# Rotating the S5 states back on GpSimd, beside VectorE's scans of the next chunk

### What is the reference?

```python
def s5_mixer(u, lam_re, lam_im, log_dt, b_re, b_im, c_re, c_im, d):
    ...
    mag = jnp.exp(lr * dt)
    ar = mag * jnp.cos(li * dt)
    ai = mag * jnp.sin(li * dt)
    ...
    _, _, xr, xi = lax.associative_scan(_complex_linear_combine, (a_r, a_i, bu_r, bu_i), axis=1)
    y = jnp.einsum('blgp,gip->blgi', xr, c_re.astype(f32)) - jnp.einsum('blgp,gip->blgi', xi, c_im.astype(f32))
    y = y.reshape(bsz, l, S5_WIDTH) + d.astype(f32) * u.astype(f32)
```

### Which lines change?

GpSimd does the rotation back of chunks 0 to 2, with four multiplications into four separate buffers (`xr_`, `rr`, `S`, `C`). TensorE sums four products instead of two in PSUM, with a negated copy of C's real part. GpSimd's third multiplication of chunk c waits until VectorE has made the additions of chunk c+1. VectorE rotates chunk 3 back itself, with four multiplications. The rotation buffers are double, the scratch tile is single, and `s5_inputs(3)` moves ahead of projections X2 and X3.

```diff
@@ buffers
-        rot_r, rot_i, tmp1, tmp2 = (cut(arena, 4896 + i * S5N, 4, SEQ) for i in range(4))
+        rot = [[cut(arena, 4896 + (2 * i + j) * S5N, 4, SEQ) for j in range(2)] for i in range(2)]
@@ gpsimd
+                nc.gpsimd.memset(Crn, 0.0)
+                pool.drain()
                 into_tiles(Cr, pr("cre"), 1.0)
-                into_tiles(Ci, pr("cim"), -1.0).then_inc(frames_ready.sem, 1)
+                into_tiles(Ci, pr("cim"), -1.0)
+                into_tiles(Crn, pr("cre"), -1.0).then_inc(frames_ready.sem, 1)
                 pool.drain()
+                for c in range(3):
+                    (rr, ri), S, C = rot[c % 2], sn[c % 2], cs[c % 2]
+                    pool.wait_ge(scanned.sem, scanned.at(L, c + 1))
+                    if c >= 1:
+                        pool.wait_ge(y_full.sem, y_full.at(L, c))
+                    nc.gpsimd.tensor_tensor(xr_, rr, C, ALU.mult)
+                    pool.drain()
+                    nc.gpsimd.tensor_tensor(rr, rr, S, ALU.mult)
+                    pool.drain()
+                    pool.wait_ge(rot_added.sem, rot_added.at(L, c + 2))
+                    nc.gpsimd.tensor_tensor(S, ri, S, ALU.mult)
+                    nc.gpsimd.tensor_tensor(C, ri, C, ALU.mult).then_inc(state_ready.sem, 1)
+                    if c < 2:
+                        pool.drain()
                 weights_lo(WHOLE[-1] + 1, UNITS)
@@ tensor
                 def s5_outputs(c):
-                    pe.wait_ge(state_ready.sem, state_ready.at(L, c + 1))
+                    if c < 3:
+                        pe.wait_ge(state_ready.sem, state_ready.at(L, c + 1))
+                    else:
+                        pe.wait_ge(last_state.sem, last_state.at(L, 1))
...
-                    for part, (mat, val) in enumerate(((Cr, xr_), (Ci, xi_))):
+                    terms = ((Cr, xr_), (Ci, rot[c % 2][0]), (Crn if c < 3 else Cr, sn[c % 2]), (Ci, cs[c % 2]))
+                    for part, (mat, val) in enumerate(terms):
                         for b in range(4):
                             m = nc.tensor.matmul(M[4 + c % 2][32 * b:32 * b + 32, 0:SEQ], mat[:, 4 * c + b, :],
-                                                 val[:, b, :], start=(part == 0), stop=(part == 1))
+                                                 val[:, b, :], start=(part == 0), stop=(part == 3))
...
                 s5_outputs(1)
+                s5_inputs(3)
                 for n in range(2, 4):
                     columns_T(J_X + n, U_UQKVX + 10 + 2 * n, wT)
-                s5_inputs(3)
                 columns_T(J_X + 4, U_UQKVX + 18, wT)
@@ scalar
                     if c >= 2:
-                        act.wait_ge(state_ready.sem, state_ready.at(L, c - 1))
+                        act.wait_ge(y_full.sem, y_full.at(L, c - 1))
                     sin_cos(turn, sn[c % 2], cs[c % 2], turn, -1.0).then_inc(trig_ready.sem, 1)
@@ vector
+                    rr, ri = rot[c % 2]
+                    if c >= 2:
+                        dve.wait_ge(y_full.sem, y_full.at(L, c - 1))
                     dve.wait_ge(trig_ready.sem, trig_ready.at(L, c + 1))
                     dve.wait_ge(bu_full.sem, bu_full.at(L, c + 1))
-                    TTn(rot_r, br, C, ALU.mult)
-                    TTn(tmp1, br, S, ALU.mult)
-                    TTn(tmp2, bi, S, ALU.mult)
-                    TTn(rot_i, bi, C, ALU.mult).then_inc(bu_read.sem, 1)
+                    TTn(tmp, bi, S, ALU.mult)
+                    TTn(rr, br, C, ALU.mult)
+                    TTn(ri, bi, C, ALU.mult)
                     dve.drain()
-                    TTn(rot_r, rot_r, tmp2, ALU.add)
-                    TTn(rot_i, rot_i, tmp1, ALU.subtract)
+                    TTn(rr, rr, tmp, ALU.add)
                     dve.drain()
-                    for v in (rot_r, rot_i):
+                    TTn(tmp, br, S, ALU.mult).then_inc(bu_read.sem, 1)
+                    dve.drain()
+                    TTn(ri, ri, tmp, ALU.subtract).then_inc(rot_added.sem, 1)
+                    dve.drain()
+                    for v in (rr, ri):
                         for b in range(4):
-                            V.tensor_tensor_scan(v[:, b, :], mag[:, 4 * c + b:4 * c + b + 1].to_broadcast([P, SEQ]),
-                                                 v[:, b, :], 0.0, ALU.mult, ALU.add)
+                            i = V.tensor_tensor_scan(v[:, b, :], mag[:, 4 * c + b:4 * c + b + 1].to_broadcast([P, SEQ]),
+                                                     v[:, b, :], 0.0, ALU.mult, ALU.add)
+                    i.then_inc(scanned.sem, 1)
                     if c >= 1:
                         s5_out(c - 1)
-                    dve.drain()
-                    TTn(xr_, rot_r, C, ALU.mult)
-                    TTn(tmp1, rot_i, S, ALU.mult)
-                    TTn(xi_, rot_r, S, ALU.mult)
-                    TTn(tmp2, rot_i, C, ALU.mult)
-                    dve.drain()
-                    TTn(xr_, xr_, tmp1, ALU.subtract)
-                    TTn(xi_, xi_, tmp2, ALU.add).then_inc(state_ready.sem, 1)
+                    if c == 3:
+                        dve.drain()
+                        TTn(xr_, rr, C, ALU.mult)
+                        dve.drain()
+                        TTn(rr, rr, S, ALU.mult)
+                        dve.drain()
+                        STT(S, ri, -1.0, S, ALU.mult, ALU.mult)
+                        TTn(C, ri, C, ALU.mult).then_inc(last_state.sem, 1)
```

More of the change, by code:

```diff
@@ L151, in build @@
         Zr, Zi, Cr, Ci = (cut(arena, 512 * i, S5TILES, 32) for i in range(4))
+        Crn = cut(arena, 15136, S5TILES, 32)
         Zflat = [cut(arena, 512 * i, 4 * P) for i in range(2)]
@@ L159, in build @@
         xflat = xn[:, :, :].rearrange("p a b -> p (a b)")
-        xr_, xi_ = cut(xflat, 0, 4, SEQ), cut(xflat, S5N, 4, SEQ)
+        xr_, tmp = cut(xflat, 0, 4, SEQ), cut(xflat, S5N, 4, SEQ)
         xsn, xdt = cut(arena, 0, TT, D), cut(arena, 2048, TT, D)
@@ L251, in build @@
         phi_ready, frac_ready, trig_ready = sig("phi_ready", 4), sig("frac_ready", 4), sig("trig_ready", 4)
-        bu_full, bu_read, state_ready, y_full = sig("bu_full", 4), sig("bu_read", 4), sig("state_ready", 4), sig("y_full", 4)
+        bu_full, bu_read, state_ready, y_full = sig("bu_full", 4), sig("bu_read", 4), sig("state_ready", 3), sig("y_full", 4)
+        rot_added, scanned, last_state = sig("rot_added", 4), sig("scanned", 4), sig("last_state", 1)
         ys5_pre, ys5_gelu, ys5_ready = sig("ys5_pre", 4), sig("ys5_gelu", 1), sig("ys5_ready", 1)
```

### What does the profiler show before the change?

How to read it: one execution, slowest core, us unless ns; L and a number is a source line. 1 busy time by engine, 2 the same in 40 slices (tenths; PEclk the granted TensorE clock), 3 DMA queues, 4 the chain that set the end, 5 groups by cost and what they waited for, 6 DMA issues and landing times.

```text
span 2229.8 us, 28042 instructions
## 1 busy us (share of the span) xinstructions
PE 1820.2 (82%) x7522; PEld 1123.7 (50%) x7522; DVE 1586.2 (71%) x3187; ACT 1013.8 (45%) x2419; POOL 950.2 (43%) x662
## 2 busy tenths in 40 slices
PE   6968998568788788787989699974888888888768
PEld 5757897434244244242467489853443343344324
DVE  5897456577877876867649953847777777777785
ACT  5446543344444444444455274442444444454343
POOL 0044767044445444444400367641445444444442
PEclk9988999789999999998999799986999999999989
DMA  4342445099999999999923244433999999999997
GB/s 184 104 132 76 151 145 177 29 411 420 422 422 421 422 422 422 422 421 414 385 77 112 78 130 155 161 114 128 420 421 422 422 422 422 422 422 421 421 390 278
DMA packets 104315, 660.12 MB, mean 296 GB/s; under 512 B 11536, under 2 KB 11536, under 8 KB 36240
## 3 DMA queue, kind: packets, MB, share of 16 engines
q0 software_dynamic: 73728, 536.90, 58.1%
q1 hardware_dynamic: 30480, 121.95, 15.8%
HBM read 656.71 MB, written 2.10 MB: 295 GB/s over the span
## 4 chain that ended last, share of the span: by engine, by line
PE 32%; DMA 24%; issue 16%; DVE 16%; POOL 4%; ACT 4%; DVEq 3%; POOLq 1%; ACTq 0%; SPq 0%
DMA arena<-in_table,idx 23%; PE psum L536 14%; PE psum L399 5%; PE psum L401 5%; PE psum L400 5%; DVE psum L1302 5%; POOL w_lo L366 3%; POOL arena L347 1%; ACT gates L1054 1%; DVEq L1305 1%; PE psum L411 1%; DVE xn L1106 1%; PE psum L709 1%; ACT small L1051 1%; DVE b_hi L1136 1%
## 5 line engine op out<-in xcount | busy, mean ns | idle before, releaser
L536 PE MATMUL psum<-arena,gates 128*128 128x512 f32 x2048 | 1008.4, 640 | 260.0 <-ACT gates L1054 257.6
L347 POOL DMA_INDIRECT arena<-in_table,idx x512 | 601.4, 1175 | 830.4 <-PE psum L536 627.6
L1302 DVE CUSTOM_DVE_ANT_0 psum<-arena,xn 128x1024 f32<-128x1024 f32 x512 | 631.7, 1234 | 276.5 <-DMA arena<-in_table,idx 243.0
L536 PEld LDWEIGHTS psum<-arena,gates 128*128 128x128 f32 x2048 | 389.0, 201 | 845.3 <-ACT gates L1054 479.5
L366 POOL TENSOR_TENSOR w_lo<-ring,w_hi 128x1024 fp32r<-128x1024 f32 x128 | 338.6, 2666 | 340.1 <-ACT w_hi L869 340.1
L1049 ACT ACTIVATE small<-small 128x1 f32<-128x1 f32 x512 | 102.7, 201 | 558.4 <-DVE small L1302 557.9
L399 PE MATMUL psum<-h_hi,w_hi 128*128 128x256 f32 x800 | 240.3, 300 | 7.3 <-DVE h_lo L1152 3.8
L400 PE MATMUL psum<-h_lo,w_hi 128*128 128x256 f32 x800 | 226.4, 283 | 0.0
L401 PE MATMUL psum<-h_hi,w_lo 128*128 128x256 f32 x800 | 226.4, 283 | 0.0
L1054 ACT ACTIVATE gates<-const,small 128x128 f32<-128x128 f32 x512 | 205.6, 402 | 41.9 <-PE psum L536 6.5
L869 ACT ACTIVATE w_hi<-ring 128x1024 fp32r<-128x1024 f32 x128 | 134.1, 1064 | 134.8 <-PE psum L401 117.2
(11 more groups left out here) (303 smaller groups left out, 2217.6 us busy)
## 6 DMA issues: line engine op xcount, KB each, us to landing
ring<-in_units SPq DMA_DIRECT2D x180, 512.0 KB, 3.4
zs<-in_wq SPq DMA_DIRECT2D x16, 1024.0 KB, 9.0
arena<-in_table,idx POOLq DMA_INDIRECT x512, 12.6
par<-in_par SPq DMA_DIRECT2D x3, 799.0 KB, 8.7
zs<-memT_scratch SPq DMA_DIRECT2D x2, 1024.0 KB, 9.1
arena<-in_mem SPq DMA_DIRECT2D x1, 1024.0 KB, 6.8
x<-in_x SPq DMA_DIRECT2D x1, 1024.0 KB, 8.8
memT_scratch<-arena SPq DMA_DIRECT2D x1, 1024.0 KB, 4.8
```

Source lines behind the costliest of these rows:

```text
L347: pool.indirect_dma_start(out=rows[:, k % SLOTS, :], out_offset=None, in_=table_d, in_offset=bass.IndirectOffsetOnAxis(ap=idx[:, tt, k:k + ...
L536: m = nc.tensor.matmul(M[2 * tt + half][:, :], diag[:, k % 4, :], rows[:, k % SLOTS, D + half * HALF:D + (half + 1) * HALF], start=(first ...
L1302: V.tensor_tensor_reduce(out=junk, in0=rows[:, s, 0:D], in1=xn[:, tt, :], scale=1.0, scalar=0.0, op0=ALU.mult, op1=ALU.add, accum_out=act_ ...
```

### What were the times without the change?

| what | us |
|---|---|
| device time, median | 2237.34 |
| profiled execution / span | 2231.6 / 2229.8 |
| busy: TensorE, VectorE, ScalarE, GpSimd | 1820.2, 1586.2, 1013.8, 950.2 |
| first S5 rotation starts, convolution starts (VectorE) | 1158.68, 1269.31 |
| VectorE busy in 1158 to 1180, 1180 to 1208, 1208 to 1238, 1238 to 1269 | 20.85 of 22, 27.44 of 28, 29.51 of 30, 30.08 of 31 |
| TensorE busy in the same stretches | 21.12, 25.64, 18.77, 21.93 |
| granted clock in the same stretches | 1.00, 0.94, 0.92, 0.78 |
| `s5_outputs` 0, 1, 2, 3 start on TensorE | 1180.27, 1200.47, 1238.46, 1264.48 |
| first low half of a Z weight starts on GpSimd | 1219.23 |

### What was expected?

VectorE, busy without a break in the S5 stage while TensorE waits, was taken as the bound. Savings less collisions and a longer path summed to a loss of 4 us a layer, 8 in all: 2245 us, range 2218 to 2268.

### What happened to the run time?

Run time went up by 1.2%.

The changed kernel takes 2264.78 us (median of 4 runs, 2263.95 to 2265.39) against 2236.68 us before, measured beside it: ratio 1.012, 95% interval 1.010 to 1.0139. It is slower by 28 us. Its profiled execution took 2264.4 us, with a span of 2262.6 us. The profiled execution of the kernel before took 2231.6 us, less than any of its four runs here (2234.67 to 2243.87), so the two traces differ by more than the medians do: 32.8 us.

What follows compares the result with a forecast made beforehand.

Steps and rivals of the forecast that it cites:

- Late states and TensorE's wait: S5 stage, second layer: state 0 at about 1185 instead of 1178 us, state 1 1216 instead of 1198; TensorE waits some 13.
- Chunk 3's sines behind a late projection: S5 stage: chunk 3's sines stand behind a projection issued after TensorE's wait, so VectorE idles about 10 us more.
- The Z weights behind GpSimd's rotation: Low halves of the Z weights stand behind chunk 2's rotation on GpSimd, starting near 1243 instead of 1219 us.
- The charge for collisions, 2.1 us each: Each GpSimd operation overlapping VectorE's scans or SBUF work costs 2.1 us; three of four do, returning 6.4 of 6.9 us per chunk.
- VectorE reaches the convolution 3 to 6 us later: End of the S5 stage: VectorE starts the convolution 3 to 6 us later; TensorE's next wait grows by about 4 us.
- Idle time of VectorE: S5 stage: VectorE idles about 10 us more, before chunk 3's sines.
- Busy time of VectorE: S5 stage: about 23 us a layer taken off VectorE; collisions return 6.4 of the 6.9 us saved per chunk.
- The gain that was expected of the change: S5 stage, second layer: TensorE's waits before output products, 10.7 us (chunk 2) and 7.9 us (chunk 3), can be won.

### Why was the prediction right in its direction and too small in its size?

The prediction was 2245 us, slower by 8 us, with a range of 2218 to 2268; measured were 2264.8 us, slower by 28.

**The main cause.** GpSimd's third multiplication of a chunk waits for VectorE's additions of the next chunk. For chunk 1 that puts the attention scores in between: in the trace GpSimd stands 19.7 us between its second and its third multiplication. With that one wait taken out, and all else of the change kept, the kernel took 2239.5 us, a ratio of 1.0003 (0.9991 to 1.0014) to the kernel before instead of 1.012. The wait does its harm together with the length of the multiplications: with the wait kept and the multiplications cut to one time step of 256, the kernel took 2236.1 us (0.9978 to 0.9997 of the kernel before). The wait makes VectorE and TensorE idle, and it puts two multiplications of each chunk on the next chunk's scans; with either the wait or the length of the multiplications gone, the kernel was level with the one before. The third and fourth multiplications touch only chunk c's buffers, which VectorE leaves alone in chunk c+1, so the wait guards no data.

**Late states and TensorE's wait: right.** State 1 was forecast some 18 us later than before, and TensorE to wait 13 us for it. State 1 came at 1236.9 us in a layer whose S5 stretch begins 17.7 us later than before, so 21 us later within the stretch, and TensorE waited 14.8 us. For state 0 it waited 5.3 us.

**Chunk 3's sines behind a late projection: right, a little small.** Forecast was an idle time of 10 us on VectorE; it is 12.8 us. Making these sines ahead of the copy of projection X2 took 19 us off the kernel (2245.5 us), with the wait at 3.9 us.

**The Z weights behind GpSimd's rotation: right, 6 us small.** Their first low half was forecast at 1243 us; with the 17.7 us of shift taken off it started at 1248.9 us. TensorE waited 6.6 us for it.

**The charge for collisions, 2.1 us each: right for the scans, but charged too often.** Two multiplications beside eight scans made 9.04 us of 4.76 us, 2.1 us each. Three of every four multiplications were charged; about two of four met scans or SBUF work. "SBUF — State Buffer" of the Trainium skill, section "Who interferes with whom", says that a VectorE instruction with two SBUF inputs contends with a GpSimd instruction that reads SBUF, and that one with at most one SBUF input does not (outside certain fast modes). The trace agrees: with a GpSimd multiplication under way, VectorE's rotation multiplications, which read one input from PSUM, kept their 1.2 us. An addition of two SBUF tiles took 2.07 us beside a multiplication, and a multiplication of two SBUF tiles 3.25 us beside GpSimd's low halves.

**The step that failed: "VectorE reaches the convolution 3 to 6 us later".** It reached it 12.9 and 10.4 us later in the two layers. Two terms of that sum were off, in opposite directions:
- Idle time of VectorE: forecast 10 us more in a layer, measured 19.8 us more in the second (2.4 to 22.2) and 19.5 us in the first. The wait that was foreseen came to 12.8 us. Another one of 6.8 us was not seen at all: ScalarE makes chunk 3's phases behind chunk 2's sines, and these now wait for the output products of chunk 0 on TensorE, no longer for the state alone. TensorE waits 5.3 us for state 0 there. Then the products, twice as many as before, take 3.6 us at a granted clock of 0.50 (1.2 GHz); before, they took 1.1 us at 1.00 (2.4 GHz), right behind other matmuls.
- Busy time of VectorE: forecast 3.8 us less in a layer (23 saved, 19.2 given back), measured 9.4 us less in the second layer and 6.5 in the first. The first two multiplications of chunks 1 and 2 fell into VectorE's idle time and cost it nothing.

The scans of chunk 3 took 19.7 us instead of 11.2, since two multiplications and five low halves fell on them. For the low halves that is a shift and no added cost: before, four of them fell on the rotation back of chunk 2. Worked out from the rows, as the time above 4.77 us for eight scans and above 1.22 us for another operation, all low halves together cost VectorE an estimated 17 us of the layer before and 16 us after.

**A stretch outside the stage.** The forecast held all else to be unchanged. Between the two traces it is not: the stretch from the gating of the SSD branch to the cross attention, which begins some 130 us after the convolution starts, grew from 94.6 and 96.0 us to 99.3 and 99.4 us. Its timeline in the second layer, before:

```profile
1436.87 0.43 DVE L1136 CAST b_hi<-arena 128x512 fp32r<-128x512 f32 x1
1437.37 0.69 DVE L1138 TENSOR_TENSOR b_lo<-arena,b_hi 128x512 fp32r<-128x512 f32 x1
```

and after:

```profile
1465.04 2.48 DVE L1159 CAST b_hi<-arena 128x512 fp32r<-128x512 f32 x1
1467.59 2.74 DVE L1161 TENSOR_TENSOR b_lo<-arena,b_hi 128x512 fp32r<-128x512 f32 x1
```

The split of the merged branches into high and low halves (a cast and a subtraction) fell between two of GpSimd's operations before, and falls on them now: 5.2 us instead of 1.1 us.

The stretch is 4.7 and 3.4 us longer in the two layers, 8 of the 33 us between the two traces. It was 98.1 to 99.7 us in all six other kernels run, whoever rotated the states. It is likely not an effect of the change but of the one profiled execution of the kernel before, which took 2231.6 us where the medians of that kernel were 2236.7 to 2240.7 us. The S5 stretches of both layers together, set against that trace, already give the difference of the medians: 0.0 us against 0.1 us less for the kernel without the wait, 10.7 against 10.3 us less with the inputs of chunk 3 back as well, 21.3 against 23.1 us less with VectorE rotating all chunks and the inputs back. The other three kernels agree within 4 us. With 6 to 9 us more outside the stage than the kernel before usually has, these sums would not come out. For the change itself the S5 stretches give 23.3 us, and the interval of the measured ratio spans 22 to 31 us. No second trace of the kernel before is there to show it, so this stays open.

**The gain that was expected of the change and did not come.** Three causes stand on top of each other. The wait was the first. Behind it, the inputs of chunk 3 had been moved ahead of two projections, where TensorE waits 8.7 us for VectorE to free the PSUM; with the wait out and the inputs back, the kernel took 2230.4 us, 0.43% faster than before. The forecast had passed over this move, and rightly so for the kernel as changed: state 1's lateness covers it. Third, GpSimd's part is itself a loss: with VectorE doing the same four multiplications for every chunk in the old order of TensorE's work, the kernel took 2217.65 us, a ratio of 0.9903 (0.9879 to 0.9928). What is useful in the change is most likely the sum in PSUM, which turns six operations of VectorE's into four: eight fewer of 1.14 us in a layer, some 9 us by estimate. That run also kept the double buffers and the changed waits, so it does not show the sum's part alone.

### What carries over to other kernels?

Before moving work to another engine, follow each result that it makes to all its consumers, in the program order of every queue: here one wait for "the next chunk" put a whole block of unrelated work between a state and TensorE, and ScalarE's sines and the weights queued behind, with a second wait right behind the first. In these runs, work moved from VectorE to GpSimd cost VectorE nothing where VectorE was idle or read one of its inputs from PSUM; each multiplication of 2.35 us that met scans took 2.1 us back. Compare it with ways to drop the work altogether, such as letting TensorE add in PSUM.

### What did the runs show of the hardware?

Scans collide with GpSimd as two-input operations on SBUF do: eight scans of 128x256 took 4.77 us alone and 9.04 us beside two multiplications, although their second input is a broadcast column. The cost goes both ways, and in the rows the engine that starts first pays less. GpSimd's multiplication of 128x1024 took 2.36 us where VectorE was idle, 2.34 us where it started 0.01 us ahead of VectorE's scans, and 3.25 us where it started 0.17 us after a VectorE operation on two SBUF tiles, which itself kept its 1.20 us. "SBUF — State Buffer" of the Trainium skill, section "SBUF: two separate sides", calls the shared pair of ports an exclusive lock that goes to whoever starts first. By that rule, as an estimate, a group of short operations should lose about the length of one GpSimd operation for each that it meets; the 2.1 us lost per operation of 2.34 us agree with it.
